# Experts: low parts of the down rows in a buffer of their own, and raw rows asked for at another point of SP's queue

## Chip, cores and metric

The kernel runs on one core of one Trainium2 chip. The metric is the device time of one execution in microseconds.

## What is computed

Two transformer blocks of two layers each, on 256 tokens of width 1024, in float32. The second layer of the first block has a mixture of experts, and the change is in that part:

```python
def swiglu(x, wg, wu, wd):
    return (jax.nn.silu(x @ wg) * (x @ wu)) @ wd

def moe_swiglu(x, router, wg, wu, wd):          # 8 experts, top 2, hidden width 2816
    ...
    out = jnp.zeros((B * S, D), jnp.float32)
    for e in range(N_EXPERTS):
        out = out + gates[:, e:e + 1] * swiglu(xt, wg[e], wu[e], wd[e]).astype(jnp.float32)
    return out.reshape(B, S, D).astype(x.dtype)
```

## The kernel before

**Products in three parts.** A float32 weight is split into a high part (a rounded copy, written by ScalarE) and a low part (raw minus high, written by VectorE), and so is the left operand. TensorE adds three products for each (L662 to L664): high times high, high times low, low times high. So each weight goes HBM, raw buffer, ScalarE, VectorE, TensorE.

**Chunks.** An expert's hidden width is cut into 11 chunks of 256 (N_FCH), so eight experts have 88 chunks. A chunk needs 2 MB of gate and up weights (two transfers of 1 MB into raw_a, two slots) and 1 MB of down rows (one transfer into raw_b, two slots). For each expert at most 128 tokens are gathered ("sparse"); a variant for more tokens (crowded) exists in the program and isn't run here. Most chunks run in hardware loops.

**The order on each engine,** walked by ffn_walk (L444) with body functions:

- SP issues all weight transfers, in order. side_a waits until the gate/up of two chunks back is split (s_alo) and issues two transfers for the chunk after next (L554). side_b then waits until TensorE has finished the down product of two chunks back (s_bused) and issues the down rows (L583). The rows of the very last chunk go to a buffer of their own, raw_c (L577).
- ScalarE, per chunk: silu of the gate half (L1652), high part of the first half of gate/up of the chunk after next (hi_a, L1646, which waits until both transfers of that gate/up have landed), high part of the transposed hidden values (hT_hi, L1660), a wait until TensorE has finished the down product of the chunk before (L1680, since hi_b is single), high part of the down rows (hi_b, L1669), second half of hi_a.
- VectorE, per chunk: product of silu and up half (rows, L2297), first half of lo_a (L2284), hT_lo (L2308), low part of the down rows (lo_b, L2321), second half of lo_a. In some chunks of an expert it also merges results and prepares the gather of the next expert (merged, y_lo, uT_lo, token_at).
- TensorE, per chunk: gate/up products of the next chunk into pp, the down product of this chunk into acc (it waits for s_blo), then the two transposes of the next chunk's hidden values (L902, which wait for rows of VectorE). In three chunks of an expert it also turns or scatters token rows (L812, L838).
- GpSimd gathers the tokens of the next expert once an expert (picked).

**Buffers.** lo_b (L209) is opened and closed ahead of raw_b (L211), so both names lie on the same bytes: VectorE writes the low part in place, over the raw rows. A slot of raw_b is therefore free only when TensorE has read the low part. raw_c (L221) lies on bytes that the attention uses at other times (sc, pT). The dense feed-forward layers use the same functions with experts == 1.

```python
slot = (b0 + c.rest) % 2
sp.wait_ge(s_bused, c.at(bu0 - 1))
sp.dma_start(raw_b[:, slot, :], weights[1][bass.ds(e * P, P), bass.ds(j * 2048, 2048)]) \
  .then_inc(s_bl[slot], 16)
```

Of the kernel before, what the change touches and what calls it, by code (L numbers as in the profile page):

```python
# [182 lines left out]
def program(nc, a, out):  # L183
    with ExitStack() as ctx:
# [36 lines left out]
        with nc.sbuf_tensor("raw_c", [P, 2048], F32) as raw_c:  # L221
            pass
# [103 lines left out]
        s_blast = sem("s_blast")  # L326
# [198 lines left out]
        def _(sp):  # L525
# [38 lines left out]
            def ffn(weights, experts, earlier, ahead=None):  # L564
# [9 lines left out]
                def last_rows():  # L574


                    sp.dma_start(raw_c[:, :], weights[1][bass.ds((experts - 1) * P, P), bass.ds((N_FCH - 1) * 2048, 2048)]) \  # L577
                      .then_inc(s_blast, 16)

                def side_b(c, e, j):  # L580
                    slot = (b0 + c.rest) % 2
                    sp.wait_ge(s_bused, c.at(bu0 - 1))
                    sp.dma_start(raw_b[:, slot, :], weights[1][bass.ds(e * P, P), bass.ds(j * 2048, 2048)]) \  # L583
                      .then_inc(s_bl[slot], 16)

                def expert(e, half, odd, last):

                    with sp.Fori(0, (N_FCH - 3) // 2) as i:
                        for r in range(2):
                            side_a(Chunk(i + half, odd + r), e, i * 2 + (r + 2))  # L590
                            side_b(Chunk(i + half, odd + r), e, i * 2 + r)
                    side_a(Chunk(half + 4, odd), e, N_FCH - 1)
                    side_b(Chunk(half + 4, odd), e, N_FCH - 3)
                    if last:
                        n["a"] = a0 + experts * N_FCH
                    if last and experts > 1:
                        ahead(0)
                        side_b(Chunk(half + 4, odd + 1), e, N_FCH - 2)
                        last_rows()
                        ahead(1)  # L600
                        return
                    for r in range(2):
                        c = Chunk(half + 4, odd + 1 + r)
                        if not last:
                            side_a(c, e + 1, r)
                        elif ahead:
                            ahead(r)
                        side_b(c, e, N_FCH - 2 + r)
# [46 lines left out]
        def _(pe):  # L655
# [186 lines left out]
            def ffn(experts, sparse=False, ahead=False):  # L842
# [67 lines left out]
                def part(c, kk, tt, e, j, halves=(0, 1)):  # L910
# [7 lines left out]
                                                                                slice(tt * P, (tt + 1) * P))  # L918
                    for h in halves:
                        cs = slice(kk * 1024 + h * 512, kk * 1024 + (h + 1) * 512)  # L920
                        mm = split3(acc[:, bank + h, :], hT_hi[:, k, ts], hT_lo[:, k, ts], hb[:, cs],
                                    lo_b[:, slot, cs], first, last)
# [616 lines left out]
        def _(act):  # L1539
# [90 lines left out]
            def ffn(experts, final=False, sparse=False, scaled=False):  # L1630
# [32 lines left out]
                def hi_rows(c, dst, src=None):  # L1663
                    slot = (b0 - 1 + c.rest) % 2
                    if src is None:
                        act.wait_ge(s_bl[slot], c.turns(0) * 16 + (base_b[slot] + 16))
                    else:
                        act.wait_ge(s_blast, 16)
                    nc.scalar.activation(dst[:, :], raw_b[:, slot, :] if src is None else src, ACT.Copy) \  # L1669
                      .then_inc(s_bhi, 1)  # L1670
# [6 lines left out]
                def down_side(c, src=None):  # L1677
# [3 lines left out]
                    hi_rows(c, hi_c if slot and not sparse else hi_b, src)  # L1681
# [9 lines left out]
                def body(c, e, j):  # L1691
# [6 lines left out]
                    if sparse and is_last(e) and isinstance(j, int) and j == N_FCH - 2:  # L1698
# [3 lines left out]
                        hi_rows(c.next(), hi_c, raw_c[:, :])  # L1702
# [8 lines left out]
                    else:  # L1711
                        silu(c)
                        hi_next(c, 0)
                        down_side(c, raw_c[:, :] if is_last_rows(e, j) else None)
# [16 lines left out]
                for c in range(k):  # L1731
                    landed[(a1 + c) % 2] += 32
                    if experts == 1 or c + 1 < k:
                        landed_b[(b0 - 1 + c) % 2] += 16
# [398 lines left out]
        def _(dve):  # L2133
# [132 lines left out]
            def ffn(experts, final=False, sparse=False, scaled=False):  # L2266
# [46 lines left out]
                def lo_b_rows(c, spare=False, own=False):  # L2313
# [3 lines left out]
                    src = raw_b[:, slot, :]  # L2317
                    if own:
                        dve.wait_ge(s_bused, c.at(bu0 - 1))
                        src = raw_c[:, :]  # L2320
                    nc.vector.tensor_tensor(lo_b[:, slot, :], src, hb[:, :].bitcast(F32),  # L2321
# [1100 lines left out]
```

## Time and profile before

| what | us |
|---|---|
| median of three timed runs | 2527.6 |
| lowest and highest | 2524.6 and 2529.05 |
| the profiled execution | 2525.0 |
| its span, first to last instruction | 2523.2 |
| of it the experts, by the table of stretches | 455 to 1222 |

The profile shows one execution. Busy times are per engine; the granted clock is that of TensorE, 1.00 being full. A timeline row gives start and duration, and in brackets the idle time ahead of it with what ended it, where there was some. Instructions of ScalarE and VectorE overlap by some 0.1 us, so the next starts shortly ahead of the end of the one before. TensorE's matmuls are pipelined, so a busy TensorE isn't one at its peak.

### The profile page before, as it was taken

How to read it: one execution, taken by the hardware profiler on the slowest of the kernel's cores; microseconds unless marked ns; L12 is line 12 of the kernel's file. 1: busy time of each engine (PE TensorE's matmuls, PEld its weight loads, DVE VectorE, ACT ScalarE, POOL GpSimd, SP SyncE). 2: the span in 40 equal slices, each digit the busy share in tenths (PEclk: the TensorE clock that was granted, in tenths of full speed). 3: DMA queues.
4: the chain of work that ended last, by engine and by line, in shares of the span. 5: the costliest groups of instructions: out<-in, count | busy, mean ns of one | idle time of the engine just before them, and what ended most of it. 6: DMA issues, size and time to landing. Idle time of an engine off the chain costs nothing.

```text
span 2523.2 us, 32303 instructions
## 1 busy us (share of the span) xinstructions
PE 2474.4 (98%) x11829; PEld 2030.5 (80%) x11829; DVE 1772.4 (70%) x1750; ACT 1395.4 (55%) x1524; POOL 248.8 (10%) x317
## 2 busy tenths in 40 slices
PE   9999999999999999999999999999999999999998
PEld 7778877788888888887788788778888888887887
DVE  5754557889889989989765666785555556778554
ACT  5543445677777777777543555454444445554533
POOL 3000022000000000000140112010014110300000
PEclk9999999999999999999999999999999999999999
DMA  8355444799999999999785443355448644435551
GB/s 274 151 217 182 167 137 179 296 370 364 366 357 364 366 365 364 367 367 354 245 264 199 152 173 147 130 209 223 177 169 256 215 156 170 163 143 200 198 185 67
DMA packets 89578, 595.83 MB, mean 236 GB/s; under 512 B 11617, under 2 KB 11761, under 8 KB 22017
## 3 DMA queue, kind: packets, MB, share of 16 engines
q1 hardware_dynamic: 77760, 558.99, 58.4%
q0 software_dynamic: 11712, 35.43, 5.1%
q8 instruction: 67, 1.10, 0.2%
q14 instruction: 39, 0.31, 0.0%
HBM read 588.09 MB, written 6.29 MB: 236 GB/s over the span
## 4 chain that ended last, share of the span: by engine, by line
PE 80%; DVE 9%; DMA 4%; ACT 4%; issue 3%; POOL 0%; SPq 0%; DVEq 0%; ACTq 0%; POOLq 0%
PE pp L662 17%; PE pp L664 17%; PE pp L663 17%; PE acc L664 7%; PE acc L662 7%; PE acc L663 7%; DVE lo_a L2814 2%; PE tp L902 2%; DMA raw_b<-in_moe_wd 1%; DVE lo_a L2193 1%; PE tp L674 1%; PE acc L1042 1%; ACT hi_a L1585 1%; DMA raw_a<-in_moe_gu 1%; DVE lo_a L2284 1%
## 5 line engine op out<-in xcount | busy, mean ns | idle before, releaser
L662 PE MATMUL pp<-hi_a,uT_hi 128*128 128x512 f32 (+1 forms) x2140 | 855.0, 400 | 5.3 <-DVE lo_a L2193 1.5
L664 PE MATMUL pp<-hi_a,uT_lo 128*128 128x512 f32 (+1 forms) x2140 | 833.8, 390 | 0.0
L663 PE MATMUL pp<-lo_a,uT_hi 128*128 128x512 f32 (+1 forms) x2140 | 832.0, 389 | 0.0
L2284 DVE TENSOR_TENSOR lo_a<-raw_a,hi_a 128x2048 fp32r<-128x2048 f32 x282 | 652.6, 2315 | 123.3 <-ACT hi_a L1646 122.7
L1646 ACT ACTIVATE hi_a<-raw_a 128x2048 fp32r<-128x2048 f32 x282 | 537.9, 1909 | 15.3 <-DMA raw_a<-in_moe_gu 13.7
L662 PEld LDWEIGHTS pp<-hi_a,uT_hi 128*128 128x128 f32 x2140 | 403.2, 188 | 87.2 <-DVE lo_a L2193 5.1
L664 PEld LDWEIGHTS pp<-hi_a,uT_lo 128*128 128x128 f32 x2140 | 402.6, 188 | 86.4
L663 PEld LDWEIGHTS pp<-lo_a,uT_hi 128*128 128x128 f32 x2140 | 403.9, 189 | 76.5
L663 PE MATMUL acc<-lo_b,hT_hi 128*128 128x512 f32 x792 | 308.2, 389 | 0.0
L2321 DVE TENSOR_TENSOR lo_b<-raw_b,hi_b 128x2048 fp32r<-128x2048 f32 x115 | 263.5, 2292 | 46.5 <-ACT hi_b L1669 45.4
L662 PE MATMUL acc<-hi_b,hT_hi 128*128 128x512 f32 x572 | 223.7, 391 | 1.6 <-DVE lo_b L2321 1.5
L664 PE MATMUL acc<-hi_b,hT_lo 128*128 128x512 f32 x572 | 223.0, 390 | 0.0
L1669 ACT ACTIVATE hi_b<-raw_b 128x2048 fp32r<-128x2048 f32 x115 | 219.8, 1912 | 3.6 <-DMA raw_b<-in_moe_wd 3.5
L1660 ACT ACTIVATE hT_hi<-tp 128x256 fp32r<-128x256 f32 (+1 forms) x143 | 66.7, 466 | 247.5 <-PE tp L902 247.5
L1585 ACT ACTIVATE hi_a<-raw_a 128x2048 fp32r<-128x2048 f32 (+1 forms) x104 | 190.7, 1875 | 22.1 <-PE pp L664 13.9
L663 PEld LDWEIGHTS acc<-lo_b,hT_hi 128*128 128x128 f32 x792 | 148.7, 188 | 30.3
L2814 DVE TENSOR_TENSOR lo_a<-raw_a,hi_a 128x2048 fp32r<-128x2048 f32 (+1 forms) x64 | 143.1, 2270 | 41.4 <-ACT hi_a L1585 39.8
L1652 ACT ACTIVATE rows<-pp,stat 128x256 f32<-128x256 f32 x88 | 41.8, 475 | 233.5 <-PE pp L664 230.7
L2308 DVE TENSOR_TENSOR hT_lo<-tp,hT_hi 128x256 fp32r<-128x256 f32 (+1 forms) x143 | 74.8, 523 | 110.1 <-ACT hT_hi L1660 110.1
L1652 ACT ACTIVATE rows<-pp 128x256 f32<-128x256 f32 x110 | 42.3, 385 | 191.3 <-PE pp L664 187.9
L2294 DVE SCALAR_TENSOR_TENSOR rows<-rows,stat,pp 128x256 f32<-128x256 f32 x88 | 41.7, 477 | 134.6 <-ACT rows L1652 134.6
L662 PEld LDWEIGHTS acc<-hi_b,hT_hi 128*128 128x128 f32 x572 | 107.4, 188 | 26.4 <-issue 3.0
(303 smaller groups left out, 2721.1 us busy)
## 6 DMA issues: line engine op xcount, KB each, us to landing
raw_a<-in_moe_gu SPq DMA_DIRECT2D x176, 1024.0 KB, 6.7
raw_a<-in_ffn_w_gu SPq DMA_DIRECT2D x88, 1024.0 KB, 6.7
raw_b<-in_moe_wd SPq DMA_DIRECT2D x87, 1024.0 KB, 8.4
raw_a<-in_w_in SPq DMA_DIRECT2D x70, 1024.0 KB, 6.8
raw_b<-in_ffn_w_down SPq DMA_DIRECT2D x44, 1024.0 KB, 5.0
raw_a<-in_ffn_gu SPq DMA_DIRECT2D x22, 1024.0 KB, 6.7
raw_a<-in_w_out SPq DMA_DIRECT2D x16, 1024.0 KB, 6.0
raw_a<-in_w_branch SPq DMA_DIRECT2D x12, 1024.0 KB, 6.1
```

The costliest lines, as they stand in the source:

```text
L662: nc.tensor.matmul(out_ap, l_hi, r_hi, start=start, stop=False, skip_group_check=True)
L663: nc.tensor.matmul(out_ap, l_hi, r_lo, start=False, stop=False, skip_group_check=True)
L664: return nc.tensor.matmul(out_ap, l_lo, r_hi, start=False, stop=stop, skip_group_check=True)
L1585: nc.scalar.activation(hi_a[:, slot, cs], raw_a[:, slot, cs], ACT.Copy) \
L1646: nc.scalar.activation(hi_a[:, slot, cs], raw_a[:, slot, cs], ACT.Copy) \
L1652: nc.scalar.activation(rows[:, tt, 0:FCH], pp[:, tt, 0:FCH], ACT.Silu, scale=pre_rstd[:, tt:tt + 1] if scaled else 1.0) \
L1660: nc.scalar.activation(hT_hi[:, ks, :].rearrange("p k s -> p (k s)"), tp[:, (g0 + c.rest) % 2, 0:tiles * S], ACT.Copy).then_inc(s_thi, 1)
L1669: nc.scalar.activation(dst[:, :], raw_b[:, slot, :] if src is None else src, ACT.Copy) \
L2284: ins = nc.vector.tensor_tensor(lo_a[:, slot, cs], raw_a[:, slot, cs], hi_a[:, slot, cs].bitcast(F32), ALU.subtract)
L2308: nc.vector.tensor_tensor(hT_lo[:, ks, :].rearrange("p k s -> p (k s)"), tp[:, (g0 + c.rest) % 2, 0:tiles * S], hT_hi[:, ks, :].rearrange( ...
L2321: nc.vector.tensor_tensor(lo_b[:, slot, :], src, hb[:, :].bitcast(F32), ALU.subtract).then_inc(s_blo, 1)
L2814: ins = nc.vector.tensor_tensor(lo_a[:, slot, cs], raw_a[:, slot, cs], hi_a[:, slot, cs].bitcast(F32), ALU.subtract)
```

## The change

For the experts VectorE writes the low part of the down rows to a single buffer lo_c, on the bytes that raw_c had, in place of lo_b; only the last chunk of all still writes in place. Since the raw rows are then no longer needed once VectorE has split them, SP waits for that (s_blo, two chunks back) and not for TensorE (s_bused), and it issues the rows ahead of the gate/up transfers of the same step (both, ahead_of). The special transfer of the last rows and its semaphore s_blast go: they are loaded as all others are. In the crowded variant VectorE gets a wait for the down product of the chunk before. The dense layers keep their order, buffer and waits.

```diff
-        with nc.sbuf_tensor("raw_c", [P, 2048], F32) as raw_c:
+        with nc.sbuf_tensor("lo_c", [P, 2048], F32R) as lo_c:
...
-                def last_rows():
-
-
-                    sp.dma_start(raw_c[:, :], weights[1][bass.ds((experts - 1) * P, P), bass.ds((N_FCH - 1) * 2048, 2048)]) \
-                      .then_inc(s_blast, 16)
-
                 def side_b(c, e, j):
                     slot = (b0 + c.rest) % 2
-                    sp.wait_ge(s_bused, c.at(bu0 - 1))
+                    if experts > 1:
+                        sp.wait_ge(s_blo, c.at(b0))
+                    else:
+                        sp.wait_ge(s_bused, c.at(bu0 - 1))
                     sp.dma_start(raw_b[:, slot, :], weights[1][bass.ds(e * P, P), bass.ds(j * 2048, 2048)]) \
                       .then_inc(s_bl[slot], 16)

+                def both(c, e, j, ahead_of):
+                    if experts > 1:
+                        side_b(c, e, j)
+                        ahead_of()
+                    else:
+                        ahead_of()
+                        side_b(c, e, j)
+
                 def expert(e, half, odd, last):

                     with sp.Fori(0, (N_FCH - 3) // 2) as i:
                         for r in range(2):
-                            side_a(Chunk(i + half, odd + r), e, i * 2 + (r + 2))
-                            side_b(Chunk(i + half, odd + r), e, i * 2 + r)
-                    side_a(Chunk(half + 4, odd), e, N_FCH - 1)
-                    side_b(Chunk(half + 4, odd), e, N_FCH - 3)
+                            c = Chunk(i + half, odd + r)
+                            both(c, e, i * 2 + r, lambda: side_a(c, e, i * 2 + (r + 2)))
+                    c = Chunk(half + 4, odd)
+                    both(c, e, N_FCH - 3, lambda: side_a(c, e, N_FCH - 1))
                     if last:
                         n["a"] = a0 + experts * N_FCH
-                    if last and experts > 1:
-                        ahead(0)
-                        side_b(Chunk(half + 4, odd + 1), e, N_FCH - 2)
-                        last_rows()
-                        ahead(1)
-                        return
...
+                    lb = lo_b[:, slot, :] if experts == 1 or is_last_rows(e, j) else lo_c
...
-                                    lo_b[:, slot, cs], first, last)
+                                    lb[:, cs], first, last)
...
-                    src = raw_b[:, slot, :]
-                    if own:
-                        dve.wait_ge(s_bused, c.at(bu0 - 1))
-                        src = raw_c[:, :]
-                    nc.vector.tensor_tensor(lo_b[:, slot, :], src, hb[:, :].bitcast(F32),
+                    lb = lo_b[:, slot, :] if experts == 1 or own else lo_c[:, :]
+                    if experts > 1 and not (sparse or own):
+                        dve.wait_ge(s_bused, c.at(bu0))
+                    nc.vector.tensor_tensor(lb, raw_b[:, slot, :], hb[:, :].bitcast(F32),
                                             ALU.subtract).then_inc(s_blo, 1)
```

## Rows read from the trace of the kernel before

**Rows 1.** The page: span, and part 1, busy time by engine.

```profile
span 2523.2 us, 32303 instructions
PE 2474.4 (98%) x11829; PEld 2030.5 (80%) x11829; DVE 1772.4 (70%) x1750; ACT 1395.4 (55%) x1524; POOL 248.8 (10%) x317
```

**Rows 2.** Table of stretches, 455 to 1222 us, the experts.

```profile
core 0: us, PE busy (x) PEld busy (x) DVE busy (x) ACT busy (x) POOL busy (x), PEclk, DMA share, GB/s
455.00:1222.00 767.00, 758.82 (x3438) 620.35 (x3437) 688.21 (x502) 560.83 (x460) 15.71 (x7) 1.00 0.93 361
```

**Rows 3.** Waits of TensorE, same stretch: us in total, times, longest.

```profile
PE tp L902 <- DVE rows L2297: 6.4, 9, 1.3
PE acc L662 <- DVE lo_b L2321: 1.5, 4, 0.7
```

**Rows 4.** Waits of ScalarE, same stretch, those for expert weights.

```profile
ACT hi_a L1646 <- DMA raw_a<-in_moe_gu: 13.7, 19, 2.4
ACT hi_b L1669 <- DMA raw_b<-in_moe_wd: 3.5, 9, 0.7
```

**Rows 5.** Timeline of TensorE, two transposes: start, us, engine, line, operation, tiles.

```profile
519.51 0.38 PE L902 MATMUL tp<-ident,rows 128*128 128x128 f32 x2
536.35 0.38 PE L902 MATMUL tp<-ident,rows 128*128 128x128 f32 x2
```

**Rows 6.** Timeline of VectorE, a plain chunk; in brackets idle time before.

```profile
522.15 2.29 DVE L2321 TENSOR_TENSOR lo_b<-raw_b,hi_b 128x2048 fp32r<-128x2048 f32 x1
524.36 2.28 DVE L2284 TENSOR_TENSOR lo_a<-raw_a,hi_a 128x2048 fp32r<-128x2048 f32 x1
527.72 2.29 DVE L2284 TENSOR_TENSOR lo_a<-raw_a,hi_a 128x2048 fp32r<-128x2048 f32 x1 [0.75 <-ACT hi_a L1646]
530.59 2.29 DVE L2321 TENSOR_TENSOR lo_b<-raw_b,hi_b 128x2048 fp32r<-128x2048 f32 x1 [0.24 <-ACT hi_b L1669]
```

**Rows 7.** Timeline of SP, issues of a plain chunk, gate/up merged.

```profile
526.83 0.86 SPq L554 DMA_DIRECT2D raw_a<-in_moe_gu  x2
528.28 0.33 SPq L583 DMA_DIRECT2D raw_b<-in_moe_wd  x1
```

**Rows 8.** DMA issues of rows 7, singly: KB, us to landing.

```profile
raw_a<-in_moe_gu SPq DMA_DIRECT2D x1, 1024.0 KB, 4.9
raw_a<-in_moe_gu SPq DMA_DIRECT2D x1, 1024.0 KB, 6.9
raw_b<-in_moe_wd SPq DMA_DIRECT2D x1, 1024.0 KB, 8.4
```

**Rows 9.** Timeline of ScalarE, first use of that gate/up.

```profile
534.28 1.92 ACT L1646 ACTIVATE hi_a<-raw_a 128x2048 fp32r<-128x2048 f32 x1
```

**Rows 10.** Timelines of ScalarE, VectorE and TensorE, rows late, 554 to 563.

```profile
554.72 1.92 ACT L1669 ACTIVATE hi_b<-raw_b 128x2048 fp32r<-128x2048 f32 x1 [0.75 <-DMA raw_b<-in_moe_wd]
555.27 0.42 DVE L2308 TENSOR_TENSOR hT_lo<-tp,hT_hi 128x256 fp32r<-128x256 f32 x1
556.67 2.29 DVE L2321 TENSOR_TENSOR lo_b<-raw_b,hi_b 128x2048 fp32r<-128x2048 f32 x1 [0.98 <-ACT hi_b L1669]
562.76 0.32 PE L902 MATMUL tp<-ident,rows 128*128 128x128 f32 x1 [0.66 <-DVE rows L2297]
```

**Rows 11.** Timelines of ScalarE and VectorE behind two gathers.

```profile
494.54 1.92 ACT L1669 ACTIVATE hi_b<-raw_b 128x2048 fp32r<-128x2048 f32 x1 [0.53 <-DMA raw_b<-in_moe_wd]
496.49 2.29 DVE L2321 TENSOR_TENSOR lo_b<-raw_b,hi_b 128x2048 fp32r<-128x2048 f32 x1
690.47 2.28 DVE L2321 TENSOR_TENSOR lo_b<-raw_b,hi_b 128x2048 fp32r<-128x2048 f32 x1
```

**Rows 12.** Timelines of SP and ScalarE, the last rows of the experts.

```profile
1203.96 0.44 SPq L577 DMA_DIRECT2D raw_c<-in_moe_wd  x1
1210.56 0.80 SPq L554 DMA_DIRECT2D raw_a<-in_ffn_w_gu  x2
1215.75 1.92 ACT L1669 ACTIVATE x_hi<-raw_c 128x2048 fp32r<-128x2048 f32 x1 [0.50 <-DMA raw_c<-in_moe_wd]
```

More of the change, by code:

```diff
@@ L325, in program @@
         s_accfront = [sem("s_accfront0"), sem("s_accfront1")]
-        s_blast = sem("s_blast")
         s_bhi = sem("s_bhi")
@@ L604, in expert @@
                         if not last:
[L605 to L608, printed above, removed]
+                            both(c, e, N_FCH - 2 + r, lambda: side_a(c, e + 1, r))
+                        else:
+                            both(c, e, N_FCH - 2 + r, lambda: ahead and ahead(r))
                 if experts == 1:
@@ L1661, in hi_hidden, with hi_rows @@
                                          tp[:, (g0 + c.rest) % 2, 0:tiles * S], ACT.Copy).then_inc(s_thi, 1)
-                def hi_rows(c, dst, src=None):
+                def hi_rows(c, dst):
                     slot = (b0 - 1 + c.rest) % 2
[L1665 to L1670, printed above, removed]
+                    act.wait_ge(s_bl[slot], c.turns(0) * 16 + (base_b[slot] + 16))
+                    nc.scalar.activation(dst[:, :], raw_b[:, slot, :], ACT.Copy).then_inc(s_bhi, 1)
                 def last_rows(c):
@@ L1675, in last_rows, with down_side @@
                     hi_rows(c, hi_c if (b0 - 1 + c.rest) % 2 else hi_b)
-                def down_side(c, src=None):
+                def down_side(c):
                     slot = (b0 - 1 + c.rest) % 2
@@ L1680, in down_side @@
                     act.wait_ge(s_bused, c.at(bu0 if sparse else bu0 - 1))
-                    hi_rows(c, hi_c if slot and not sparse else hi_b, src)
+                    hi_rows(c, hi_c if slot and not sparse else hi_b)
                 def head():
@@ L1701, in body @@
                         down_side(c)
-                        hi_rows(c.next(), hi_c, raw_c[:, :])
+                        hi_rows(c.next(), hi_c)
                         hi_next(c, 1)
@@ L1713, in body @@
                         hi_next(c, 0)
-                        down_side(c, raw_c[:, :] if is_last_rows(e, j) else None)
+                        down_side(c)
                     hi_next(c, 1)
@@ L1732, in ffn @@
                     landed[(a1 + c) % 2] += 32
-                    if experts == 1 or c + 1 < k:
-                        landed_b[(b0 - 1 + c) % 2] += 16
+                    landed_b[(b0 - 1 + c) % 2] += 16
                 n["bu"] += k - 1
```

## The prediction

> **What bounds the kernel now.** I read the page first: a span of 2523.2 us, in which TensorE is busy for 98% [rows 1]. The profiled execution's own time is 2525.0 us, 1.8 us more than its span, and the median of the three timed runs is 2527.6 us. I work every step against 2525.0 and add the 2.6 us at the end. About 0.2% of the time, 5.1 us, is what a measurement of this kernel can tell from no change.
>
> The change reaches only the experts, so the second view is the table of stretches, for 455 to 1222 us, where the experts run [rows 2]. There TensorE is busy for 758.82 of 767.00 us at a granted clock of 1.00, the upper of its two levels. So **8.2 us of TensorE idle time is all that any new order of the transfers can win**, and the 16 DMA engines are busy for 0.93 of the same stretch: that is the thing to watch.
>
> The third view is who TensorE waits for in that stretch [rows 3]. It waits for VectorE alone: 6.4 us in nine places ahead of the transposes of the hidden values (L902), where VectorE is late with rows (L2297), and 1.5 us in four places ahead of the down product, where VectorE is late with lo_b. No row names a DMA. A transfer reaches TensorE only by making ScalarE late, which makes VectorE late. ScalarE's waits tell which transfers do so [rows 4]: 13.7 us in 19 places for gate/up (raw_a), 3.5 us in nine places for down rows (raw_b). The change asks for the second kind earlier. **The larger sum is for the kind that it puts behind.**
>
> **What moves in a plain chunk.** A pair of chunks takes TensorE 536.35 - 519.51 = 16.84 us [rows 5]. In one of them VectorE ends lo_b at 522.15 + 2.29 = 524.44 and the second half of lo_a at 524.36 + 2.28 = 526.64 [rows 6]. SP issues gate/up 0.19 us after that, at 526.83, and the down rows at 528.28, when TensorE has finished the down product of two chunks back [rows 7]. After the change SP waits for lo_b of two chunks back, so the down rows can go at 524.44 + 0.19 = 524.63, which is 3.65 us earlier, and ahead of gate/up.
>
> Landings follow from the DMA view [rows 8]. The three transfers of that chunk need 4.9, 6.9 and 8.4 us from their issue; the second gate/up half is issued about 0.53 us behind the first (half of the merged 0.86 us, and a gap), so they land near 531.7, 534.3 and 536.7: some 2.5 us apart. An idle queue lands a megabyte in 4.9 us. In the new order the down rows land at 524.63 + 4.9 = 529.5, which is **7.2 us earlier**, and the two gate/up halves at 532.0 and 534.5, **about 0.25 us later** than the 534.3 of before. ScalarE starts hi_a on them at 534.28 [rows 9], so before there is no slack at this point, and the 0.25 us is passed on. VectorE takes it up: it idles 0.75 us ahead of lo_a for hi_a, and 0.24 us ahead of lo_b for hi_b [rows 6]. The second idle time is what lo_b loses nothing of as long as the delay is below it; so a plain chunk costs 0 to 0.05 us on VectorE and nothing on TensorE.
>
> SP's queue: behind the new wait stand the gate/up issues, on the same in-order queue. Their own wait is for lo_a's second half, which VectorE starts after lo_b, 2.2 us later [rows 6], so nobody is held up by it. VectorE's new wait on TensorE's count stands only in the variant for crowded experts, which the trace doesn't run. In the variant that runs, ScalarE already waits for the down product of the chunk before ahead of hi_b (L1680), so a single buffer for the low parts adds no wait. The low parts are written by the same instruction on the same shape; in place it takes 2.29 us, and lo_a, which is not in place, 2.28 to 2.29 us [rows 6]: nothing.
>
> **What it wins.** Of the nine waits for down rows, one reaches TensorE in full: ScalarE waits 0.75 us, VectorE then idles 0.98 us ahead of lo_b, and TensorE 0.66 us ahead of L902 [rows 10]. With the rows there, lo_b starts behind hT_lo (555.27 + 0.42 = 555.69) and hi_b (554.72 - 0.75 + 1.92 = 555.89), some 0.77 us earlier, which is more than the 0.66 us. I count -0.66. In a second place ScalarE waits 0.53 us for rows, but VectorE starts lo_b with no idle time shown, straight behind its own earlier work, which gate/up had made late; the next such place at 690.47 is the same [rows 11]. I take -0.1 for the first and nothing for the second: **the longest waits are chains through gate/up, not through down rows.**
>
> **What it costs.** In the chunks where VectorE has extra work (y_lo, merged, the gather) its cushion is gone and a delay of gate/up goes through. Eight experts have one chunk each that is tight; at 0 to 0.05 us each that is 0 to 0.4 us, and I take +0.2. The upper end, 0.25 us in each, would be 2.0 us. When the queue is never empty, as behind a gather, gate/up has the same number of transfers ahead of it in either order, so nothing is added there.
>
> **The last rows.** Before, they go to a buffer of their own, issued at 1203.96; after, they wait for lo_b of two chunks back, which ends about 2.2 us ahead of the gate/up issue at 1210.56, so at 1208.4. With 4.9 us they land at 1213.3, and ScalarE took them at 1215.75 after waiting 0.50 us [rows 12]. That is 2.4 us to spare, so it wins at most the 0.50 us. The gate/up pair issued ahead of it now has a row transfer ahead of itself and loses the 0.25 us of the plain chunk, 0.3 us at most, at the same place. Between -0.5 and +0.3 I take 0.
>
> **Sum:** -0.66 - 0.1 + 0.2 = -0.6 us, so 2524.4 us for the profiled execution and 2527.0 us for the median.
>
> A rule of the Trainium skill speaks against any gain: DMA: Bandwidth & Descriptors, section Specifications, gives the limit of HBM for one core as about 358 GB/s. The trace differs: the whole stretch moved 361 GB/s with engines idle for 0.07 of it [rows 2], and transfers land 2.5 us apart [rows 8], which is 1.05 MB / 2.5 us = 419 GB/s, an estimate. By the rule the stage would be bound by its bytes, and the sum would be 0 instead of -0.6.
>
> **The rivals.**
>
> (a) **The gate/up loop becomes the clock, slower.** In the new order gate/up comes behind rows that are requested at the end of lo_b. The loop over two chunks is 0.19 + 4.9 + 2.5 + 2.5 = 10.1 us from lo_b's end to landing, then hi_a to the start of lo_a 1.95, lo_a 2.21 to the next start, hT_lo 0.35 and lo_b 2.29: 6.8 us more. That is 16.9 us against TensorE's 16.84 [rows 5, 6, 8]. Before, the loop from lo_a's end is 0.19 + 4.9 + 2.5 + 6.8 + 2.2 = 16.6 us. So the reserve shrinks from 0.2 to about nothing, and 0.1 us more on a landing makes it 17.0: 0.08 us a chunk, 7 us over 88 chunks, or 2532 us profiled and 2534.6 us as a median. It decides once the delay has used up the 0.75 us ahead of lo_a, after nine chunks at that rate; an expert has eleven, and three of them have extra work on TensorE which sheds it. Against it: that shedding, and 0.75 us in hand. For it: nothing else is as close. At 16.9 us it costs nothing at all.
>
> (b) **Gate/up lands earlier too, faster.** If the rows use the idle time of the queue that lies ahead of gate/up now, the late gate/up of the gathers catches up as well. ScalarE's 13.7 us [rows 4] stand behind most of the 7.9 us of [rows 3]. Half of it would be -4 us, all of it -8: 2519.6 to 2523.6 us. Against it: the queue has one idle gap per chunk in either order, ahead of gate/up now and ahead of the rows then, and the row that would fill the gap is the one that comes ahead of gate/up.
>
> (c) **The bytes are the bound, nothing moves.** If the engines are full in the way that counts, the rows only change places with gate/up and the one win of 0.7 us turns up as a gate/up wait: 2527.6 us. The rule of the Trainium skill above would end here. For it: DMA engines busy for 0.93 [rows 2]. Against it: TensorE alone takes 8.42 us a chunk and three transfers at 2.5 us take 7.5.
>
> (d) **It doesn't ask earlier after all**, because VectorE ends lo_b late exactly where the rows are late. Then each wait of [rows 4] stays, 2527.6 us. The plain chunk, with 3.65 us, speaks against it; it has no more than a few hundredths.
>
> **How the numbers follow.** The forecast, 2527.0 us, gets 0.70, (c) and (d) together 0.10, (a) 0.11, (b) 0.09. Of (a) some two thirds lies above 5.1 us, of (b) about half. The timed runs of before lie between 2524.6 and 2529.05, so a median of the changed kernel may be some 2 us off by itself; that gives the forecast 0.01 on each side. Faster by over 0.2%: 0.06; slower: 0.09; within: 0.85. The range takes in the bounds of the unknown costs (-1.3 to +2.3 around 2527.6), the scatter of the runs and the nearer halves of (a) and (b): 2523.5 to 2532.
>
> **What would show it.** In the profile of the changed kernel: ScalarE's wait for raw_b gone or below 0.5 us; raw_b's median to landing near 4.9 us instead of 8.4; ScalarE's wait for raw_a in as many places or more, 11 to 18 us; TensorE's wait for lo_b down from 1.5 to some 0.8 us and for rows from 6.4 to near 6; TensorE's idle time in the experts near 7.6 us. The prediction is wrong if TensorE's idle time there falls below 4 us (b), or if it rises over 12 us with raw_a's waits in most of the 88 chunks (a).

## The result, and the profile after

The change makes the kernel slower. The median of six timed runs is 2546.5 us (2539.0 to 2556.9) against 2529.1 us for five runs of the kernel before: a ratio of 1.0063 on record, 95% interval 1.0048 to 1.0078 (the quotient of these two medians is 1.0069). Single executions far above the others of their kernel, such as 6832.6 us in a sixth run of the kernel before and 3072.5 us in one of the twelve of experiment 4, are left out of medians and ratios. The forecast was 2527.0 us in a range of 2523.5 to 2532. **Rival (a), gate/up as the clock, is what happened**, here at a higher price than the 2534.6 us written beside it; another set of runs (experiment 8) has its median at 2534.7.

The page of the changed kernel, span and busy time, answers [rows 1]:

```profile
span 2555.1 us, 32302 instructions
PE 2492.7 (98%) x11829; PEld 2042.0 (80%) x11829; DVE 1765.0 (69%) x1750; ACT 1393.0 (55%) x1524; POOL 249.0 (10%) x317
```

The profiled execution is the longest of the six, 2556.9 us, so its waits lie on the high side; its span is 31.9 us longer than that of before. Two stretches make that up. The first low part of an expert's rows starts at 471.47 instead of 460.69 us, 10.8 us later, and from the first to the last of the 88 the experts take 777.9 instead of 757.0 us, 20.9 us more (starts of the instructions that split the rows, read singly). The first part is not the change's doing: two later profiles of the same program (experiments 7 and 8) have that start at 459.5 and 460.5 us. Table of stretches of the changed kernel, the end of the layer ahead and the experts; columns as in [rows 2]:

```profile
425.00:468.00 43.00, 39.62 (x200) 35.81 (x199) 24.51 (x50) 16.11 (x21) 3.87 (x8) 0.72 0.48 173
455.00:1240.00 785.00, 764.44 (x3427) 619.26 (x3426) 677.31 (x500) 552.48 (x457) 15.72 (x7) 0.99 0.91 348
```

The granted clock is 0.72 over the first of these stretches, the mean of full speed and a piece at the lower of the two levels; before it was 1.00 there. The two later profiles have 1.00 in their experts and lose the same 20 us there, and the five other runs of this set, at a mean clock of 0.997 to 0.998 against 0.992 in the profiled one, still take 2539.0 to 2548.5 us; so the clock is no cause of the loss. In the second stretch TensorE idles 785.00 - 764.44 = 20.6 us; the kernel before idles 11.0 us in the same 785 us, which for it take in more of the layer behind, and 8.2 us in the experts alone [rows 2]. DMA share and GB/s both lie below [rows 2] (0.93 and 361).

Waits of TensorE, then of ScalarE, in the 785 us: total us, times, longest. They answer [rows 3] and [rows 4]:

```profile
PE acc L659 <- DVE lo_c L2313: 12.4, 19, 1.5
PE tp L899 <- DVE rows L2290: 7.7, 13, 1.5
```

```profile
ACT hi_a L1644 <- DMA raw_a<-in_moe_gu: 84.6, 66, 3.7
```

The row for raw_b in the experts is gone, as the change wants. The one for raw_a went from 13.7 us in 19 places to 84.6 us in 66, and TensorE's wait for the low parts of the rows (lo_b, now lo_c) from 1.5 us in four places to 12.4 us in 19. The page's list of issues, KB each and median us from issue to landing, answers [rows 8]:

```profile
raw_a<-in_moe_gu SPq DMA_DIRECT2D x176, 1024.0 KB, 7.0
raw_b<-in_moe_wd SPq DMA_DIRECT2D x88, 1024.0 KB, 4.9
```

The rows need 4.9 instead of 8.4 us, gate/up 7.0 instead of 6.7 us. One place where that reaches TensorE, from the timelines of SP, ScalarE, VectorE and TensorE of the changed kernel (start, us, engine, line, operation, tiles, idle time before):

```profile
528.95 0.33 SPq L579 DMA_DIRECT2D raw_b<-in_moe_wd  x1
531.10 0.85 SPq L553 DMA_DIRECT2D raw_a<-in_moe_gu  x2
...
539.96 1.92 ACT L1644 ACTIVATE hi_a<-raw_a 128x2048 fp32r<-128x2048 f32 x1 [1.88 <-DMA raw_a<-in_moe_gu]
...
541.91 2.29 DVE L2277 TENSOR_TENSOR lo_a<-raw_a,hi_a 128x2048 fp32r<-128x2048 f32 x1 [2.53 <-ACT hi_a L1644]
544.12 0.42 DVE L2301 TENSOR_TENSOR hT_lo<-tp,hT_hi 128x256 fp32r<-128x256 f32 x1
544.45 2.29 DVE L2313 TENSOR_TENSOR lo_c<-raw_b,hi_b 128x2048 fp32r<-128x2048 f32 x1
...
546.87 0.49 PE L659 MATMUL acc<-hi_b,hT_hi 128*128 128x512 f32 x1 [0.86 <-DVE lo_c L2313]
```

Read it from the bottom. TensorE idles 0.86 us for lo_c; lo_c stands on VectorE behind hT_lo and lo_a; lo_a began 2.53 us late because hi_a did; hi_a waited 1.88 us for a gate/up that SP had asked for at 531.10. No row is late anywhere in the chain. SP could not ask sooner, since it waits for lo_a of two chunks back, and that is how the delay goes round.

**A figure used below** is the time from the issue of the first half of a chunk's gate/up to the landing of the second, over 86 chunks (worked out from the issues and landings of each trace; no view groups them). Its median is 7.35 us before and 8.21 us in the changed kernel. The loop over two chunks is this time, 0.19 us ahead of it, and from the landing 6.8 us to the end of lo_c plus 2.2 us to the end of lo_a's second half: 16.5 us before, 17.4 us after (17.1 and 17.3 by the medians of the two later profiles), against 16.84 us of TensorE [rows 5].

### The profile page after: what moved, and what is told of

It is laid out like the page before. It is cut to its first block, busy times and chain, and to the rows that moved or that the text cites. A ratio compares the mean times of both kernels' runs of the same rounds, so it can differ in the third digit from the quotient of the medians.

```text
span 2555.1 us, 32302 instructions
## 1 busy us (share of the span) xinstructions
PE 2492.7 (98%) x11829; PEld 2042.0 (80%) x11829; DVE 1765.0 (69%) x1750; ACT 1393.0 (55%) x1524; POOL 249.0 (10%) x317
## 4 chain that ended last, share of the span: by engine, by line
PE 70%; DVE 11%; DMA 8%; issue 5%; ACT 4%; POOL 0%; SPq 0%; DVEq 0%; POOLq 0%; ACTq 0%
PE pp L659 15%; PE pp L661 15%; PE pp L660 15%; DMA raw_a<-in_moe_gu 7%; PE acc L659 6%; PE acc L661 6%; PE acc L660 6%; DVE lo_a L2277 3%; DVE lo_a L2806 2%; ACT hi_a L1644 2%; DVE lo_c L2313 1%; PE tp L899 1%; PE tp L671 1%; PE acc L1040 1%; DVE lo_a L2186 1%
## 5 line engine op out<-in xcount | busy, mean ns | idle before, releaser
L1644 ACT ACTIVATE hi_a<-raw_a 128x2048 fp32r<-128x2048 f32 x282 | 538.1, 1910 | 87.0 <-DMA raw_a<-in_moe_gu 84.6
L1583 ACT ACTIVATE hi_a<-raw_a 128x2048 fp32r<-128x2048 f32 (+1 forms) x104 | 190.7, 1875 | 21.9 <-PE pp L661 13.7
L2313 DVE TENSOR_TENSOR lo_c<-raw_b,hi_b 128x2048 fp32r<-128x2048 f32 x87 | 198.9, 2286 | 5.2 <-ACT hi_b L1664 5.0
L660 PE MATMUL acc<-lo_b,hT_hi 128*128 128x512 f32 x444 | 173.0, 390 | 0.0
L660 PE MATMUL acc<-lo_c,hT_hi 128*128 128x512 f32 x348 | 135.8, 390 | 0.0
```

The costliest lines, as they stand in the source:

```text
L660: nc.tensor.matmul(out_ap, l_hi, r_lo, start=False, stop=False, skip_group_check=True)
L1583: nc.scalar.activation(hi_a[:, slot, cs], raw_a[:, slot, cs], ACT.Copy) \
L1644: nc.scalar.activation(hi_a[:, slot, cs], raw_a[:, slot, cs], ACT.Copy) \
L2313: nc.vector.tensor_tensor(lb, raw_b[:, slot, :], hb[:, :].bitcast(F32), ALU.subtract).then_inc(s_blo, 1)
```

## The experiments

Theory L says that this loop is the clock, so whatever delays the landing of gate/up lengthens the kernel and whatever shortens the loop wins. The rivals: the new buffer or the new wait costs by itself; the number of bytes or of requests ahead of gate/up is what counts; the bytes of the whole stage are the bound.

**1. The order alone undone.** The changed kernel, buffer and wait kept, with gate/up issued first in all but the last two chunks:

```diff
-    if experts > 1:
+    if experts > 1 and rows_first:
         side_b(c, e, j)
         ahead_of()
```

> The changed kernel with one thing put back: SP issues gate/up ahead of the down rows again, in all chunks but the last two of the last expert. The buffer lo_c and the wait for VectorE's split stay. Theory L (in the new order gate/up lands later, and the loop over two chunks from VectorE's lo_c to the landing of gate/up and back to lo_c is longer than the 16.84 us that TensorE needs for two chunks, so this loop is the clock): gate/up lands as early as before, so 2526 to 2531 us, with ScalarE's wait for raw_a back from 84.6 to below 20 us. Theory B (the own buffer or the early arrival of the rows makes some engine slower): no better than the changed kernel, 2540 to 2550 us. Theory C (the queue moves its bytes less well when requests come singly): gate/up and rows come together again, so also 2526 to 2531 us.

Measured: 2532.4 us (2526.2 to 2540.9, 12 runs), ratio 1.0014 (1.0001 to 1.0026). ScalarE's and TensorE's waits in 455 to 1240 us:

```profile
ACT hi_a L1644 <- DMA raw_a<-in_moe_gu: 21.6, 27, 2.4
PE acc L659 <- DVE lo_c L2313: 3.4, 6, 1.4
```

The issue-to-landing figure is back at 7.40 us and the wait for gate/up at a quarter, both a little above what theory L had, as is the time. So the order is what delays gate/up; the buffer and the wait together leave at most 0.26%. Two things weaken the comparison of times: the profiled run, 2526.2 us, is the lowest of its twelve, and the changed kernel was not run on this chip. Its own loss varies from 0.19 to 0.63% (experiment 8), and the lower end can't be told from the 0.14% here.

**2. The order alone done.** The kernel before, with the rows ahead of gate/up in the experts, but low parts in place and the old wait for the down product (one of the places, without its condition on experts):

```diff
-    side_a(Chunk(i + half, odd + r), e, i * 2 + (r + 2))
     side_b(Chunk(i + half, odd + r), e, i * 2 + r)
+    side_a(Chunk(i + half, odd + r), e, i * 2 + (r + 2))
```

> The kernel before with the order alone changed: the rows are issued ahead of gate/up in the experts, but still written over in place and still behind the wait for TensorE's down product of two chunks back. That wait ends some 1.5 us after gate/up could be issued, and the rows' transfer takes 2.5 us, so gate/up lands 4 us later than before. Theory L: the loop over two chunks grows from 16.6 to 20.6 us against TensorE's 16.84, which is 1.9 us a chunk and some 160 us over 87 chunks: 2640 to 2700 us. Theory B: the own buffer isn't there, so 2527 to 2532 us. Theory C: all three requests go out together, so no second gap in the queue, 2527 to 2535 us.

Measured: 2648.1 us (one run). The same two waits:

```profile
ACT hi_a L1655 <- DMA raw_a<-in_moe_gu: 240.1, 75, 4.4
PE acc L671 <- DVE lo_b L2330: 71.1, 53, 3.1
```

Here gate/up also waits in SP's queue behind rows that wait for TensorE, and its figure is 9.14 us. A loop made longer by more costs more, as theory L has it. It also shows what the buffer and the early wait are for: with the old wait this order costs 118 us, not 17. Not all of that need be the loop: seven pieces between 487 and 935 us of this run, 27 us in all, are at the lower level of TensorE's clock, which can be worth up to 14 us, an estimate (half of 27).

**3. A shorter loop.** If the loop is the clock, ScalarE can take each half of gate/up when it lands; the first half lands about 2.5 us ahead of the second. The changed kernel with a semaphore of its own for the first half:

```diff
-                      .then_inc(s_al[slot], 16)
+                      .then_inc(s_am[slot] if apart and g == 0 else s_al[slot], 16)
...
-                    if part == 0:
-                        act.wait_ge(s_al[slot], c.turns(0) * 32 + (base[slot] + 32))
+                    if experts > 1:
+                        if part == 0:
+                            act.wait_ge(s_am[slot], c.turns(0) * 16 + 16)
+                        else:
+                            act.wait_ge(s_al[slot], c.turns(0) * 16 + (base[slot] + 16))
```

> The changed kernel, with order, buffer and waits of SP as they are, but the first gate/up half of the experts has a semaphore of its own, and ScalarE begins hi_a on it without waiting for the second half. Theory L: this takes one landing interval, 2.5 us, out of the loop (17.2 to 14.7 us against TensorE's 16.84), so the whole loss goes: 2524 to 2530 us, ScalarE's wait for raw_a below 15 us. Theory B and theory C: the transfers and buffers are the same, so nothing or little is won, 2538 to 2550 us.

Measured: 2521.7 us (2517.5 to 2526.6, 8 runs), ratio 0.9964 (0.9950 to 0.9977).

```profile
ACT hi_a L1654 <- DMA raw_a<-in_moe_gu: 8.0, 9, 1.9
ACT hi_a L1654 <- DMA raw_a<-in_ffn_w_gu: 4.9, 1, 4.9
PE acc L660 <- DVE lo_c L2324: 4.4, 3, 3.7
```

The loss is gone and some 8 us are won, more than the 2524 to 2530 us that theory L had. Of TensorE's 4.4 us, 3.7 stand at the end, behind the next layer's first gate/up, for which this kernel still waited as a whole.

**4 and 5. The shorter loop with gate/up first:** the same edit in the kernel before (4), and in the kernel of experiment 1 (5).

> The same separation of the two gate/up halves in the kernel before. Theory L: the loop was 16.6 us there, just below TensorE's 16.84, and only disturbed chunks lost; the 13.7 us of ScalarE's waits for raw_a mostly go, and of TensorE's 8.2 us of idle time in the experts some 3 us, so 2524 to 2528 us. Theory B and C: 2528 to 2531 us, as before.

> The own buffer and the new wait, gate/up issued ahead of the rows again (but for the last two chunks), and ScalarE begins on the first gate/up half alone. It tells what the 8 us come from that the changed kernel with the halves apart won against the kernel before (2521.7 us). If they need the rows early in the queue as well as a short gate/up loop (the rows' waits were 12.7 us on ScalarE in the kernel before with its halves apart): no gain here, 2527 to 2531 us, with ScalarE's wait for raw_b above 8 us. If the own buffer and the wait for VectorE's split do it by themselves: 2520 to 2524 us, the order making no difference once the halves are apart.

Measured: 2528.2 us (11 runs), ratio 1.0007 (0.9994 to 1.0020), and 2531.5 us (12 runs), ratio 1.0009 (0.9997 to 1.0022). ScalarE's wait for experts' weights in the first, then in the second:

```profile
ACT hi_b L1679 <- DMA raw_b<-in_moe_wd: 12.7, 17, 1.8
```

```profile
ACT hi_b L1674 <- DMA raw_b<-in_moe_wd: 24.8, 20, 2.2
```

Neither wins. For the first I had 2524 to 2528 us and a gain; the median lies at the upper edge, but the ratio shows no gain, so it is a miss: with gate/up taken early the rows come last, and ScalarE waits for them instead. **The rows early and the short loop are worth something together and nothing that these runs show singly.**

**6. The shorter loop to the end.** Experiment 3 with the next layer's first two chunks included:

```diff
-                    ffn(moe, N_EXPERTS, 2, lambda j: first(ffn1[0], j))
+                    ffn(moe, N_EXPERTS, 2, lambda j: first(ffn1[0], j, True))
```

> The changed kernel with the gate/up halves apart in all chunks, those of the layer that follows the experts too. In the run without the latter ScalarE waited 4.9 us for the whole of the first of those chunks (its second half lands behind the down rows) and TensorE 3.7 us for lo_c at the same place, once. That should go: 2521.7 less some 2 to 3.7 us, 2517 to 2521 us.

> The changed kernel with ScalarE waiting for each half of gate/up by itself, once more on the chip of the run beside it. The loop is 2.5 us shorter up to hi_a, so by theory L TensorE never waits for it: 2516 to 2523 us, ScalarE's wait for raw_a under 5 us in the experts. Rival: the 10 us of its first run belonged to that chip, and it comes out within 0.2% of the kernel before.

Measured: 2518.8 us (5 runs), ratio 0.9957 (0.9944 to 0.9970), and on another chip 2520.7 us (6 runs), ratio 0.9967 (0.9951 to 0.9983). It beats both kernels, by some 10 us the one before. On the chip of the first five, in the same set, the changed kernel takes 2529.0 to 2546.3 us (experiment 8), and the slowest of the five takes 2522.2: same requests, same order, one wait shortened. From the first profile, the table of stretches over the 88 chunks and the two waits:

```profile
461.00:1211.00 750.00, 747.86 (x3399) 614.72 (x3398) 682.43 (x496) 548.28 (x453) 15.71 (x7) 1.00 0.92 366
```

```profile
ACT hi_a L1650 <- DMA raw_a<-in_moe_gu: 0.7, 1, 0.7
PE tp L900 <- DVE rows L2296: 2.8, 4, 1.2
```

TensorE idles 2.1 of 750 us. The stretch moves 366 GB/s against 361 [rows 2], and TensorE is busy through it: the bytes were no bound, rival (c) is out. In the profile of the second set gate/up is as late as in the changed kernel, 8.21 us to the second landing and 5.68 to the first (8.21 and 5.69 there), and ScalarE's wait for it is 2.8 us instead of 84.6. **So landings as late as these cost nothing by themselves; the loop that waits for both halves does.**

**7. What makes gate/up late.** The prediction priced the rows ahead of gate/up by bytes: a megabyte, 2.5 us, of which 2.2 us pass before gate/up is asked for. So I put only half of the rows ahead, and the other half behind gate/up, one request each:

```diff
+    sp.dma_start(raw_b[:, slot, 0:1024], ...).then_inc(s_bm[slot], 16)
     ahead_of()
+    sp.dma_start(raw_b[:, slot, 1024:2048], ...).then_inc(s_bl[slot], 16)
```

> The changed kernel with each transfer of down rows cut in two, half a megabyte ahead of gate/up and half behind it (but for the last two chunks). Theory L: half the bytes stand ahead of gate/up, so it lands 1.2 us earlier than in the changed kernel; the loop over two chunks falls from some 17.8 us to 16.6, about TensorE's 16.84, and most of the loss goes: 2527 to 2535 us, ScalarE's wait for raw_a between 20 and 50 us (84.6 in the changed kernel). If it is not the bytes ahead of gate/up but that any request stands alone ahead of it, 2540 to 2550 us.

Measured: 2569.0 us (2560.1 to 2576.1, 5 runs), ratio 1.0157 (1.0136 to 1.0178), where I had 2527 to 2535, or 2540 to 2550 by the other reading: both missed, and the price by bytes is wrong. Three more runs took that apart. The first fetches only the first half of each chunk's rows (the second half is fetched once per slot, ahead of the experts, so part of the down product uses old weights). The second asks for both halves of gate/up in one request of 2 MB. The third is the changed kernel again, on the chip of the second.

```diff
-    sp.dma_start(raw_b[:, slot, :], weights[1][..., bass.ds(j * 2048, 2048)])
+    sp.dma_start(raw_b[:, slot, 0:1024], weights[1][..., bass.ds(j * 2048, 1024)])
```

> The changed kernel, but each row request of the experts brings the first half of its columns only, 0.5 MB; the second half is fetched once per slot ahead of the experts and never again, so that a part of the down product uses old weights. Theory L (the loop from lo_c's end to the landing of gate/up and on to the next lo_c is the clock): half a megabyte less ahead of gate/up lets it land about 1.2 us earlier, some 9.7 instead of 10.9 us behind lo_c, the loop is 16.5 us, under TensorE's 16.84; ScalarE's wait for raw_a falls under 15 us and the time to 2518 to 2527 us. Rival N (a request ahead on an idle queue makes gate/up late whatever its bytes, as the half rows ahead in the run at 2569 us seemed to say): nothing is won, 2534 to 2547 us, raw_a over 50 us.

```diff
-    for g in range(2):
-        sp.dma_start(raw_a[:, slot, g * 2048:(g + 1) * 2048], ...)
+    sp.dma_start(raw_a[:, slot, :], weights[0][..., bass.ds(j * 4096, 4096)])
```

> The changed kernel with both halves of gate/up in one request of 2 MB, so two requests a chunk instead of three; ScalarE starts hi_a when all of it has landed, as in the changed kernel. Theory L by bytes: rows 4.9 us, then 2 MB at 2.5 us each: gate/up lands 10.1 to 10.9 us behind lo_c, as before; 2530 to 2547 us and raw_a 30 to 85 us. Rival N (the number of requests makes landings late, as four of them a chunk gave 2569): the gate/up lands at 10.0 us or earlier, raw_a under 20 us, 2517 to 2528 us. If it is above 2550, the single request lands later than two.

> The changed kernel as it is, beside the two runs below. So far its medians were 2546.5 and 2534.7 us, so 2534 to 2547 us, and ScalarE's wait for raw_a in the experts 66 to 85 us.

| kernel | median us | ratio, interval | ScalarE's wait for gate/up | issue to landing of gate/up |
|---|---|---|---|---|
| half the rows, nothing for the rest | 2547.3 | 1.0065, 1.0041 to 1.0088 | 94.3 us, 67 times | 8.47 us |
| gate/up in one request | 2543.3 | 1.0052, 1.0034 to 1.0069 | 57.8 us, 64 times | 7.94 us |
| changed kernel, that chip | 2545.8 | 1.0050, 1.0030 to 1.0070 | 79.2 us, 66 times | 8.10 us |
| half ahead, half behind | 2569.0 | 1.0157, 1.0136 to 1.0178 | 114.8 us, 57 times | 9.07 us |

**Half a megabyte less ahead of gate/up wins nothing** that these runs show: the first came out as its rival N had it, 0.3 us above that range, though the changed kernel itself was not run on its chip, and its rows come in pieces half as long, which no run separates from their bytes. It moves 291 GB/s in the 785 us against 348 and is no faster, a second sign that the bytes of the stage are no bound. One request less wins nothing that the medians show either; the second came out as theory L by bytes had it. (The profiled run of the second, 2534.0 us, is the lowest of its eight, so its waits are on the low side.) The list of issues of the half-rows kernel, 455 to 1240 us, and one chunk of it in the timeline of SP and in stretches of 1 us:

```profile
raw_a<-in_moe_gu SPq DMA_DIRECT2D x168, 1024.0 KB, 6.8
raw_b<-in_moe_wd SPq DMA_DIRECT2D x86, 512.0 KB, 3.7
```

```profile
607.23 0.33 SPq L584 DMA_DIRECT2D raw_b<-in_moe_wd  x1
609.43 0.90 SPq L554 DMA_DIRECT2D raw_a<-in_moe_gu  x2
```

```profile
608.00:609.00 1.00, 1.00 (x6) 0.82 (x5) 1.00 (x1) 0.39 (x1) 0.00 (x0) 1.00 0.74 127
609.00:610.00 1.00, 1.00 (x6) 0.84 (x5) 0.54 (x2) 0.85 (x1) 0.00 (x0) 1.00 0.90 365
610.00:611.00 1.00, 1.00 (x7) 0.79 (x7) 0.00 (x0) 1.00 (x2) 0.00 (x0) 1.00 1.06 180
611.00:612.00 1.00, 1.00 (x6) 0.82 (x5) 0.90 (x1) 1.00 (x3) 0.00 (x0) 1.00 0.57 221
612.00:613.00 1.00, 1.00 (x6) 0.82 (x5) 1.00 (x1) 1.00 (x1) 0.00 (x0) 1.00 1.02 426
```

The last two numbers of a stretch are DMA share and GB/s. The rows, asked for at 607.23, begin slowly (127 GB/s at a share of 0.74), run at 365 for about one microsecond and land at 610.95, 3.7 us from their issue. Gate/up, asked for at 609.43, 1.5 us ahead of that landing, begins slowly a second time: 180 and 221 GB/s, with 426 only from 612 on, and its first half lands 6.3 us from its issue, against the 4.9 us of [rows 8]. In the changed kernel the rows of 1 MB are still running when gate/up arrives, which saves the second start: in the mean over 85 chunks no half microsecond of the first 3 us behind gate/up's issue falls below 363 GB/s, where the half-rows kernel falls to 105 (worked out from the trace's packets). But it leaves more of the rows ahead of gate/up. The two prices come out alike, 8.1 to 8.5 us.

**The slow start is not what makes gate/up late.** The kernel before has it too: its gate/up of [rows 7], asked for at 526.83, comes 1.4 us ahead of the landing of the rows before it (1.3 us in the median), and in the mean over the chunks its stream falls to 121 GB/s. Two stretches of that chunk in the kernel before:

```profile
527.00:528.00 1.00, 1.00 (x6) 0.76 (x5) 0.28 (x1) 0.69 (x1) 0.00 (x0) 1.00 1.06 262
528.00:529.00 1.00, 1.00 (x7) 0.87 (x6) 1.00 (x1) 0.64 (x2) 0.00 (x0) 1.00 0.54 164
```

Still its first half lands in 4.9 us. What differs is the end. Each transfer has 16 completions in the trace, as many as there are DMA engines, and it has landed with the last. From the issue of gate/up's first half, median us over 85 chunks (worked out from the traces):

| kernel | 1st completion | 8th | 15th | 16th, the landing |
|---|---|---|---|---|
| before | 4.34 | 4.57 | 4.78 | 4.85 |
| gate/up first (experiment 1) | 4.30 | 4.56 | 4.81 | 4.90 |
| changed, first profile | 4.66 | 4.83 | 5.12 | 5.69 |
| changed, the two later profiles | 4.46, 4.70 | 4.63, 4.87 | 4.87, 5.16 | 5.34, 5.52 |
| half the rows, nothing for the rest | 4.37 | 4.64 | 5.18 | 5.83 |

**Of the 0.84 us by which the first half is later in the changed kernel's first profile, 0.34 us are there at the fifteenth completion, and the rest is the last completion alone.** In the later two it is 0.09 of 0.49 and 0.38 of 0.67. Halving the rows brings the eighth completion back to within 0.07 us of the kernel before, and the sixteenth not at all. Which engine comes last and what holds it up, the completions don't tell: that stays open. With the other half of the rows behind gate/up, every request of the queue is late (9.07 us for gate/up), and which part of its 22 us more comes from that I leave open too.

**8. How far the loss varies.** The changed kernel once more:

> The changed kernel as it is, once more, beside the three others. Its first profile had a stretch of 24 us at the lower level of TensorE's clock where the experts begin, which its other runs, 10 to 18 us shorter, seem not to have had. Theory L: without that stretch the loss against the kernel before is that of the loop alone: 2538 to 2549 us, ScalarE's wait for raw_a in the experts 70 to 95 us, TensorE's idle time there 17 to 22 us. If the lower clock is part of the cause, the run without it comes near the kernel before, below 2535 us.

Measured: 2534.7 us (2529.0 to 2546.3, 10 runs), ratio 1.0019 (1.0007 to 1.0031), on another chip; the median lies below what theory L had and just under the 2535 us that were to speak for the clock. With the run in the table above, the loss on three chips is 0.63, 0.19 and 0.50%. Stretch and waits of its profiled execution, 2545.6 us:

```profile
455.00:1240.00 785.00, 762.42 (x3430) 619.17 (x3428) 684.38 (x499) 558.51 (x458) 15.72 (x7) 1.00 0.89 351
```

```profile
ACT hi_a L1644 <- DMA raw_a<-in_moe_gu: 66.4, 51, 4.3
PE acc L659 <- DVE lo_c L2313: 16.3, 17, 2.4
```

The clock is 1.00 here. From the first to the last low part the experts take 777.5 us, and 777.8 us in the third chip's profile, against 757.0 before: the 20 us are there without the slow piece of the first profile, which is why I still hold the clock to be no part of the cause. The profiled execution is the second longest of its ten, so its 20 us are not the median's loss, which is 5.6 us here, and the spread of 17 us lies between executions on one chip and not only between chips. Why one execution loses next to nothing and another 17 us is not settled. Two sides of it are shown: the loop lies within 0.6 us of TensorE's 16.84 us by its medians, so that 0.1 us on it is 4.4 us over 88 chunks; and even within the first profile experts 7 and 8 take 96.6 and 83.9 us against 95.9 and 82.8 before, while experts 4 and 5 take 101.9 and 102.2 us against 95.9 and 97.1.

## Why the prediction was wrong, and where it was right

**The step that failed is the gate/up landing in a plain chunk.** It was put at "about 0.25 us later" and priced at 0 to 0.05 us a chunk on VectorE and nothing on TensorE. By the working's own sum gate/up would need 7.7 us from first issue to second landing (526.83 to 534.5). Measured, it needs 8.2 us (7.9 and 8.1 in the other two profiles) instead of 7.35, which is 0.6 to 0.9 us more than before. The working added a landing spacing of 2.5 us, read from three requests issued back to back [rows 8], to rows that go out alone 2.2 us ahead. In that order the first half of gate/up lands 2.9 us behind the rows (median), and the rows themselves, at 4.9 us in the median, need 5.5 us or more in a quarter of the chunks and 7.6 us in one of twenty. The 4.9 us of [rows 8], read as those of an idle queue, are those of a queue whose rows have 1.3 us to go, and there gate/up hardly depends on them: in the third of the chunks with the slowest rows it needs 7.4 us in the median, in the third with the quickest 7.3. In the changed kernel it is 9.1 and 7.7 us: what delays the rows goes with a delay of gate/up. And the last of the 16 completions comes late by itself (experiment 7), for a reason that stays open.

**The second step that failed is the cushion.** The working let VectorE's idle times of 0.24 and 0.75 us [rows 6] take up the delay. But they lie inside a loop that comes round every two chunks, so a delay that makes the loop longer than TensorE's 16.84 us comes back each time. Rival (a) wrote that loop down as 16.9 us and called it free; by its own figures it was already 0.05 us too long. By the medians it is 17.1 to 17.4 us, which is 0.15 to 0.28 us a chunk, or 13 to 25 us over 88 chunks; the profiles show 20.5 to 20.9 us between the first and the last low part. So the mechanism of (a) held, and its price of 7 us came from the same mis-sized landing; by the medians of the three sets the loss is 17, 6 and 14 us, so for one set that price was near. Of its two counter-arguments, the 0.75 us ahead of lo_a is a waiting time inside the loop and not a store, and the chunks with extra work did not shed all of the delay (19 waits for lo_c remain).

**The signs that it named told the case.** Idle time of TensorE over 12 us with waits for raw_a in most chunks was to mean (a): 20.6 us and 66 places. The signs for the forecast failed, but for those on the rows: raw_a at 84.6 us instead of 11 to 18, the wait for the low parts at 12.4 us instead of 0.8.

**The range was too narrow.** The 8.2 us of idle time was called all that could be won. By the profiles that bound just held: the span of experiment 6 is 2515.0 us, 8.2 us under that of before, of which 6.8 us lie between the first and the last low part (750.2 against 757.0); its medians differ by some 10 us, more than a bound read from one execution allows. And nothing bounds a loss, and the range gave it 4.4 us.

**What was right.** The rows land in 4.9 us and ScalarE's wait for them is gone. The buffer of its own for the low parts adds no wait that shows: experiment 1 keeps it and stays within 0.26% of before. SP's in-order queue holds nobody up by the new wait itself. The second part of the loop, from landing to the end of lo_c, is 6.8 us in a plain chunk, as worked out (hi_a at 521.95 to lo_c's end at 526.44 + 2.28 = 528.72):

```profile
521.95 1.92 ACT L1644 ACTIVATE hi_a<-raw_a 128x2048 fp32r<-128x2048 f32 x1 [0.75 <-DMA raw_a<-in_moe_gu]
526.44 2.28 DVE L2313 TENSOR_TENSOR lo_c<-raw_b,hi_b 128x2048 fp32r<-128x2048 f32 x1
```

The win of 0.8 us on late rows cannot be told apart from the loss around it. The rule by which the bytes of the stage are its bound would have given no change: the Trainium skill, DMA: Bandwidth & Descriptors, section Specifications, with about 358 GB/s for a core. The runs differ: 348 GB/s in the slower kernel, 366 in the faster one, with the same weights to fetch.

## What to carry to other kernels

When a change puts one transfer ahead of another, write down the loop that the second one closes (split, issue, landing, split again) and compare it with the bound engine's period before pricing single waits; a loop within a few per cent of that period has no reserve, however small the visible waits are. A landing spacing read from requests issued back to back (2.5 us) need not hold for a request that arrives behind a lone one on a queue that had run dry (2.9 us here). Look at the last completion of a transfer and not at the typical one: in experiment 7, with half the rows, half of the completions were nearly as early as before the change and the landing was not. A loop through a transfer can be shortened without moving bytes, by waiting for each half of it by itself; here that turned 0.2 to 0.6% lost into 0.3 to 0.4% won.

## What the runs showed of the hardware

- **A dry queue starts slowly.** In the first one to two microseconds of a request's data the engines show shares of 0.6 to 1.1 and move 127 to 221 GB/s, against 426 later (stretches of experiment 7); the kernel before shows it as well. 0.5 MB need 3.7 us and 1 MB some 4.8 us from issue to landing on the queue of SP.
- By these two sizes half a megabyte costs 1.1 us beyond a fixed 2.6 us, an estimate from two kernels. The Trainium skill, DMA: Bandwidth & Descriptors, section Anatomy of one DMA, gives for GpSimd's path some 2.0 us and 436 GB/s; the rate would be 1.2 us for half a megabyte, an estimate, and agrees; the fixed part is larger here, on SP's path.
- **A landing is that of the slowest engine.** In one chunk of the changed kernel (gate/up issued at 611.29) 15 of the 16 completions of the first half are in by 616.30 us, by the trace, and the landing is at 617.35. The Trainium skill, same page, section on why a DMA increments its semaphore by 16, says that the engines finish independently and that only the full count means all has landed; the completions agree.
- **A long piece at the clock's lower level turned up once**, from 439.0 to 462.9 us in the first profile of the changed kernel: a mean of 0.72 over 43 us is 24 us at half speed and the rest at full. TensorE had idled 1.77 us ahead of L671 at 431.61; in the kernel before it is 0.28 us at that place, in the two later profiles, which don't have the piece, 0.96 and 1.17. Every trace has shorter pieces of 3 to 7 us; the kernel before has them at 102.0, 412.6 and 1238.6 us and at its end.
